# The pool half of an output projection in seven-product form, between the plain quarters of its other half

## The chip, the cores and the metric

The kernel runs on one core of one Trainium2 chip. The time is device microseconds (us) of one execution; the median of three runs of the kernel before is 957.45 us (957.39 to 957.48). Engines are named as in the profile: PE is the matrix engine (PEld its weight loads), DVE, ACT and POOL the vector, scalar and general engines, SP the engine that issues most transfers.

## The reference

One decoder layer in float32, for 256 tokens of width 2048:

```
h = RMSNorm(x)
[b, c, xt, v] = h @ W_in                      # 2048 -> 4 x 1024
y_conv = b * causal_depthwise_conv3(c * xt)
y_pool = scale * per-group-linear(trailing_mean_w(v) - v)
x = x + concat(y_conv, y_pool) @ W_out        # 2048 -> 2048
x = x + relu(RMSNorm(x) @ W_up)^2 @ W_down    # 2048 -> 8192 -> 2048
out = RMSNorm(x)
```

## The kernel before

Weights stream from memory in pieces of 1 MB (128 x 2048 floats: four k-tiles of 128 rows by 512 columns) into four raw slots `w_raw`. Every matrix product is made of three: the operands are split in a high part (ACT copies into a rounded type, `w_hi`) and a low part (DVE subtracts, `w_lo`); high x high, low x high and high x low are summed in PSUM. So each weight piece costs one ACT and one DVE operation, and PE can begin with it when its high part is there (semaphore `hi_ready`) and finish when the low part is (`lo_ready`). There are four split buffers: piece g may be split only when PE is through with piece g - 4 (`chunk_used`).

PE works through: eight blocks of w_in (512 columns each, four pieces), with the small products of the pool between block 5 and 6 (`pool_job`); four blocks of w_out (`row_block`, lines 484 to 508), tokens as rows, each 4 pieces x 24 matmuls of 512 columns; two leading blocks of w_up; and then a loop in which each turn takes one block of w_up and one half of a slice of w_down. The pool half of w_out's rows comes first in each block, the conv half second. The pool results are scaled and split on ACT and DVE behind each pool job (line 792, line 1025), the conv results behind blocks 6 and 7 of w_in (`b_block`, line 1191: ACT takes half of the block's sum out of PSUM, DVE adds the other half, line 982, and multiplies twice, lines 1011 and 1194).

The w_down part is already in a form with seven products instead of eight: a 2 x 2 arrangement of token halves, k halves and column halves, where some products take sums of activations (`part_0`, `part_1`) and sums of weight quarters. `term` (line 588) makes one such product of 12 matmuls; `fold` (line 1264) adds or subtracts its PSUM bank into x on DVE, and some products go on in a bank from which an earlier one has been folded. The weight sums are made in memory buffers `sums` (in `mix_mem`): SP loads a base quarter (`load_sum_base`), POOL lets a transfer accumulate a second onto it (t3, `make_t3`, line 388), adds a third with a tensor operation (t2, line 396), and accumulates two more sums by transfer (t1 into a raw slot, t4, lines 402 and 404).

Each engine runs its own list in order and waits on semaphores; nothing is reordered. The order is written out by hand. A transfer is issued when its engine comes to it, so a wait on SP's or POOL's list holds back all transfers behind it.

At the end RMSNorm is made by token halves: ACT sums squares, DVE makes the reciprocal root, both scale quarters of x, and eight stores of 256 KB go out.

## Time and profile before

| | |
|---|---|
| median of three runs | 957.45 us |
| the profiled execution's own time | 957.97 us |
| its span, first to last instruction | 956.2 us |
| PE busy (matmul) | 943.8 us, 99% |
| DVE, ACT, POOL busy | 797.3, 533.2, 125.3 us |
| mean granted clock of PE | 0.997 of full speed |
| moved by transfers | 240.99 MB, 252 GB/s |

The span is shorter than the time by what lies around the program. Matmuls are pipelined: one of 512 columns is shown with about 390 ns, but the next starts after about 227, so what a group costs is read from start to start.

### The profile page before, as it was taken

Reading aid. Unit: us, or ns where it says so; the run is one execution under the profiler, and the core shown is the slowest. Engines: PE = TensorE matmul, PEld = TensorE weight load, DVE = VectorE, ACT = ScalarE, POOL = GpSimd, SP = SyncE. Lnnn points to the kernel's source line nnn. Section 1 sums busy time; section 2 is a strip of 40 time slices with the busy share of each in tenths; the row PEclk is TensorE's granted clock in tenths of the full one; section 3 lists DMA queues with packets and bytes.
Section 4 is the critical chain, followed back from the end, with each engine's and each line's share of the span. In section 5 each row is a group of like instructions: output and inputs, shape, how many; then the busy total and the mean of one; then the engine's idle time right before and its main releaser. Section 6 shows DMA issues by size and latency. Waiting matters only on the chain.

```text
span 956.2 us, 12035 instructions
## 1 busy us (share of the span) xinstructions
PE 943.8 (99%) x4908; PEld 812.2 (85%) x4908; DVE 797.3 (83%) x619; ACT 533.2 (56%) x427; POOL 125.3 (13%) x69
## 2 busy tenths in 40 slices
PE   9999999999999999999999999999999999999995
PEld 8888888888888888888888888888888888888884
DVE  6697778665556599899989989989998998999897
ACT  7744335344444576475666557556555755656464
POOL 0000000000000203202030330203212030211200
PEclk9999999999999999999999999999999999999998
DMA  9966452655456599898989989898988989899682
GB/s 335 410 224 224 177 202 87 237 199 197 178 176 223 196 290 282 284 259 275 318 264 295 266 271 279 281 318 244 315 247 270 296 286 312 234 321 241 231 239 101
DMA packets 36195, 240.99 MB, mean 252 GB/s; under 512 B 4016, under 2 KB 4144, under 8 KB 7856
## 3 DMA queue, kind: packets, MB, share of 16 engines
q1 hardware_dynamic: 29088, 190.46, 51.1%
q0 software_dynamic: 6624, 48.24, 26.2%
q10 hardware_dynamic: 432, 1.57, 0.4%
q8 instruction: 37, 0.61, 0.2%
q14 instruction: 14, 0.11, 0.0%
HBM read 238.16 MB, written 2.10 MB: 251 GB/s over the span
## 4 chain that ended last, share of the span: by engine, by line
PE 98%; DMA 1%; DVE 0%; ACT 0%; DVEq 0%; issue 0%
PE ps L412 37%; PE ps L415 19%; PE ps L597 10%; PE ps L595 10%; PE ps L601 10%; PE ps L494 9%; PE ps L638 2%; PE ps L644 1%; DMA first<-params 1%; PE ps L437 0%; PE ps L480 0%; DVE x L1412 0%; PE ps L436 0%; PE ps L439 0%; PE ps L468 0%; ACT cross L715 0%
## 5 line engine op out<-in xcount | busy, mean ns | idle before, releaser
L412 PE MATMUL ps<-act_a,w_hi 128*128 128x512 f32 x1536 | 367.2, 390 | 1.4 <-ACT w_hi L742 1.4
L412 PEld LDWEIGHTS ps<-act_a,w_hi 128*128 128x128 f32 x1536 | 285.0, 188 | 58.4 <-DVE act_a L1025 1.5
L1241 DVE TENSOR_TENSOR w_lo<-w_raw,w_hi 128x2048 fp32r<-128x2048 f32 x120 | 327.8, 2732 | 2.1 <-ACT w_hi L818 1.2
L818 ACT ACTIVATE w_hi<-w_raw 128x2048 fp32r<-128x2048 f32 x120 | 229.3, 1913 | 52.7 <-PE ps L601 45.0
L415 PEld LDWEIGHTS ps<-act_a,w_lo 128*128 128x128 f32 x1536 | 198.4, 191 | 8.4
L415 PE MATMUL ps<-act_a,w_lo 128*128 128x256 f32 x1536 | 201.3, 283 | 0.0
L975 DVE TENSOR_TENSOR w_lo<-w_raw,w_hi 128x2048 fp32r<-128x2048 f32 x52 | 118.5, 2290 | 60.3 <-ACT w_hi L681 59.6
L597 PE MATMUL ps<-w_hi,act_b 128*128 128x512 f32 x420 | 164.2, 391 | 0.0
L595 PE MATMUL ps<-w_hi,act_b 128*128 128x512 f32 x420 | 164.0, 390 | 0.0
L681 ACT ACTIVATE w_hi<-w_raw 128x2048 fp32r<-128x2048 f32 x52 | 98.9, 1912 | 64.3 <-PE ps L415 39.0
L818 ACT ACTIVATE w_hi<-mix_mem 128x2048 fp32r<-128x2048 f32 x45 | 86.0, 1912 | 86.2 <-PE ps L415 86.2
L1241 DVE TENSOR_TENSOR w_lo<-mix_mem,w_hi 128x2048 fp32r<-128x2048 f32 x45 | 103.1, 2290 | 35.3 <-ACT w_hi L818 34.9
L396 POOL TENSOR_TENSOR mix_mem<-mix_mem,w_raw 128x2048 f32<-128x2048 f32 x15 | 85.0, 5664 | 265.2 <-DMA w_raw<-w_quads 241.7
L601 PE MATMUL ps<-w_lo,act_b 128*128 128x512 f32 x420 | 112.2, 389 | 0.0
L601 PEld LDWEIGHTS ps<-w_lo,act_b 128*128 128x128 f32 x420 | 78.8, 188 | 16.4
L597 PEld LDWEIGHTS ps<-w_hi,act_b 128*128 128x128 f32 x420 | 79.1, 188 | 15.0
L595 PEld LDWEIGHTS ps<-w_hi,act_b 128*128 128x128 f32 x420 | 79.1, 188 | 14.7
L386 POOL DMA_DIRECT2D mix_mem<-w_quads x30 | 26.2, 874 | 364.1 <-DMA mix_mem<-w_quads 257.4
L1271 DVE TENSOR_TENSOR x<-x,ps 128x512 f32<-128x512 f32 x105 | 71.4, 680 | 1.2 <-PE ps L601 0.5
L494 PE MATMUL ps<-w_hi,act_b 128*128 128x512 f32 x256 | 68.7, 390 | 0.0
L494 PEld LDWEIGHTS ps<-w_hi,act_b 128*128 128x128 f32 x256 | 47.8, 188 | 9.7
L832 ACT ACTIVATE cross<-ps 128x1024 f32<-128x1024 f32 x16 | 16.4, 1025 | 54.6 <-PE ps L415 54.6
(100 smaller groups left out, 474.6 us busy)
## 6 DMA issues: line engine op xcount, KB each, us to landing
w_raw<-w_stream SPq DMA_DIRECT2D x108, 1024.0 KB, 6.3
w_raw<-w_quads SPq DMA_DIRECT2D x49, 1024.0 KB, 8.1
mix_mem<-w_quads POOLq DMA_DIRECT2D x30, 1024.0 KB, 9.3
mix_mem<-w_quads SPq DMA_DIRECT2D x15, 1024.0 KB, 4.8
w_raw<-w_quads POOLq DMA_DIRECT2D x15, 1024.0 KB, 10.4
w_raw<-w_stream SPq DMA_DIRECT2D x16, 256.0 KB, 7.7
x<-x_rows SPq DMA_DIRECT2D x2, 1024.0 KB, 17.2
out<-x SPq DMA_DIRECT2D x7, 256.0 KB, 2.7
```

The lines of the kernel that those rows point to most:

```text
L396: pool.tensor_tensor(out=sums[d % 2], in0=sums[d % 2], in1=w_raw[:, 2, :], op=ALU.add)\
L412: return pe.matmul(ps[:, bank, :], weights_hi, act, start=first, stop=False)
L415: return pe.matmul(ps[:, bank, 0:S], weights_lo, act[:, 0:S], start=False, stop=last)
L494: mm = pe.matmul(ps[:, NT * parity + t, :], a[:, at:at + P], cols, start=first and i == 0, stop=last and i == 2)
L595: pe.matmul(to, quads[:, quad, k, 0:P], weights_of(w_hi, g, k), start=first and k == 0, stop=False, skip_group_check=not first)
L597: pe.matmul(to, quads[:, quad, k, P:2 * P], weights_of(w_hi, g, k), start=False, stop=False, skip_group_check=not first)
L601: mm = pe.matmul(to, quads[:, quad, k, 0:P], weights_of(w_lo, g, k), start=False, stop=k == CK - 1, skip_group_check=not first)
L681: act.activation(w_hi[:, c, :], w_raw[:, c, :], ACT.Copy).then_inc(hi_ready, 1)
L818: act.activation(w_hi[:, g % 4, :], raw, ACT.Copy).then_inc(hi_ready, 1)
L975: dve.tensor_tensor(out=w_lo[:, c, :], in0=w_raw[:, c, :], in1=w_hi[:, c, :].bitcast(F32), op=ALU.subtract)\
L1241: dve.tensor_tensor(out=w_lo[:, g % 4, :], in0=raw, in1=w_hi[:, g % 4, :].bitcast(F32), op=ALU.subtract).then_inc(lo_ready, 1)
L1271: dve.tensor_tensor(out=to, in0=to, in1=ps[:, bank, :], op=op).then_inc(folded, 1)
```

## The change

The pool half of w_out is computed in seven products. Its weights are taken as quarters of 512 rows by 512 columns; a unit o is 1024 of the 2048 columns. The list of a unit is eleven pieces (`out_order`): seven products, named s7_t3, a11_b11, n6_t2, a12_b21, s5_t1, a22_t4, n3_b22 after their activation and weight operands, and the four plain quarters of the conv half, a_n0, a_n1, b_n0, b_n1 (24 matmuls each; a and b are the first and second half of the conv rows, n0 and n1 the column halves). The conv activations now lie in `act_a`, the four sums of pool activations (`combo`) in the place where the conv ones were.

For them ACT scales the pool results a second time into plain float buffers (`held`, `cross`), DVE makes the four sums, and both split them. The weight sums are made as in the w_down part; the buffer of unit 0 is the second half of `mix_mem` (free when the convolution is done, `taps` 6), that of unit 1 the first (free when the last w_in block has been used, `value_ready` 2). The transposes of the new x come after a unit or inside the next and now use the banks of the plain quarters. The last pieces of the old streaming loop and the leading w_up blocks get their own lists. At the end, one fold moves behind the root of token half 0, and that half is scaled and stored earlier.

```diff
--- before.py
+++ after.py
+OUT_UNITS = 2
+OUT_ITEMS = 22
+FIRST_UP = FIRST_OUT + 6
+SKIPPED = CHUNKS * FIRST_UP - CHUNKS * FIRST_OUT - OUT_ITEMS
...
+def out_order():
+
+    return [(name, o) for o in range(OUT_UNITS)
+            for name in ("s7_t3", "a11_b11", "a_n0", "n6_t2", "a12_b21", "a_n1", "s5_t1", "a22_t4",
+                         "b_n0", "n3_b22", "b_n1")]
+
+
+OUT = {name: CHUNKS * FIRST_OUT + i for i, name in enumerate(out_order())}
 
...
+        sums_out = (mix_mem[:, u_at:u_at + CHUNK_W], mix_mem[:, 0:CHUNK_W])
+        combos = (4, 5, 6, 7)
+        combo_a, combo_b = val[:, :, 0:P], val[:, :, P:S]
...
+
+            last_in = CHUNKS * (FIRST_OUT - 1)
+            sp.wait_ge(taps, 6)
+            load_out(sums_out[0], 0, 1, 0, out_base_loaded[0])
+            load_out_raw(0, 0, 0, 2, last_in)
+            load_out_raw(1, 0, 1, 2, last_in + 1)
+            load_out_raw(2, 0, 0, 0, last_in + 2)
+            load_out_raw(3, 0, 0, 1, last_in + 3)
+            load_out_raw(0, 0, 0, 3, OUT["a_n0", 0])
+            sp.wait_ge(value_ready, 2)
+            load_out(sums_out[1], 1, 1, 0, out_base_loaded[1])
+            load_out_raw(3, 0, 1, 1, OUT["a12_b21", 0])
+            load_out_raw(1, 0, 1, 3, OUT["a_n1", 0])
+            load_out_raw(2, 1, 0, 0, OUT["s5_t1", 0])
...
+            def add_out(to, o, n, c, added):
+                pool.dma_start(to, w_stream[CHUNKS * (FIRST_OUT + 2 * o + n) + c, :, :],
+                               accum_op=ALU.add).then_inc(added, 16)
+
+            def make_out_t3(o):
+                pool.wait_ge(out_base_loaded[o], 16)
+                add_out(sums_out[o], o, 1, 1, out_t3_added[o])
+
+            make_out_t3(0)
+            for o in range(OUT_UNITS):
+                pool.wait_ge(lo_ready, OUT["s7_t3", o] + 1)
+                pool.wait_ge(raw_loaded[2], 16 * out_raws(2, o, 0))
+                pool.tensor_tensor(out=sums_out[o], in0=sums_out[o], in1=w_raw[:, 2, :], op=ALU.add)\
+                    .then_inc(out_t2_added, 1)
+                if o == 0:
+                    make_out_t3(1)
+                pool.wait_ge(out_t2_added, o + 1)
+                pool.wait_ge(lo_ready, OUT["a11_b11", o] + 1)
+                add_out(w_raw[:, 2, :], o, 1, 0, out_t1_added[o])
+                pool.wait_ge(lo_ready, OUT["n6_t2", o] + 1)
+                add_out(sums_out[o], o, 0, 1, out_t4_added[o])
+
...
             gemm_block(6, act_a, 0)
             gemm_block(7, act_a, 1)
-            for j in range(OUT_BLOCKS):
-                row_block(FIRST_OUT + j, j % 2, 0, turn_after=j - 1 if j else None)
-
...
+            def out_term(which, o, bank, first):
+
+                g = OUT[which, o]
+                to = ps[:, bank, :]
+                if which in ("a11_b11", "a12_b21", "a22_t4"):
+                    tile, t = {"a11_b11": (0, 0), "a12_b21": (CK, 0), "a22_t4": (CK, 1)}[which]
+                    of_hi = [act_b[:, tile + k, P * t:P * (t + 1)] for k in range(CK)]
+                    of_lo = [act_b[:, tile + k, S + P * t:S + P * (t + 1)] for k in range(CK)]
+                    pe.wait_ge(act_ready, 2)
+                else:
+                    nth = ("s7_t3", "s5_t1", "n6_t2", "n3_b22").index(which)
+                    of_hi = [quads[:, combos[nth], k, 0:P] for k in range(CK)]
+                    of_lo = [quads[:, combos[nth], k, P:2 * P] for k in range(CK)]
+                    pe.wait_ge(combo_lo, nth + 1)
+                pe.wait_ge(hi_ready, g + 1)
+                for k in range(CK):
+                    pe.matmul(to, of_hi[k], weights_of(w_hi, g, k),
+                              start=first and k == 0, stop=False, skip_group_check=not first)
+                    pe.matmul(to, of_lo[k], weights_of(w_hi, g, k),
+                              start=False, stop=False, skip_group_check=not first)
+                pe.wait_ge(lo_ready, g + 1)
+                for k in range(CK):
+                    mm = pe.matmul(to, of_hi[k], weights_of(w_lo, g, k),
+                                   start=False, stop=k == CK - 1, skip_group_check=not first)
+                mm.then_inc(chunk_used, 1)
+
+            def out_plain(which, o):
+
+                g = OUT[which, o]
+                second, n = which[0] == "b", int(which[-1])
+                tile = 2 * CK + (CK if second else 0)
+                bank = row_bank(n)
+                pe.wait_ge(act_ready, 4 if second else 3)
+                pe.wait_ge(hi_ready, g + 1)
+                for k in range(CK):
+                    for at in (0, S):
+                        for t in range(HALVES):
+                            pe.matmul(ps[:, bank + t, :], act_a[:, tile + k, at + P * t:at + P * (t + 1)],
+                                      weights_of(w_hi, g, k), start=not second and k == 0 and at == 0,
+                                      stop=False)
+                pe.wait_ge(lo_ready, g + 1)
+                for k in range(CK):
+                    for t in range(HALVES):
+                        mm = pe.matmul(ps[:, bank + t, :], act_a[:, tile + k, P * t:P * (t + 1)],
+                                       weights_of(w_lo, g, k), start=False,
+                                       stop=second and k == CK - 1)
+                last = which == "b_n1" and o == OUT_UNITS - 1
+                mm.then_inc(chunk_used, 1 + (SKIPPED if last else 0))
+
...
+            pe.wait_ge(summed, turn(FIRST_OUT - 2) + 1)
+            for o in range(OUT_UNITS):
+                if o:
+                    pe.wait_ge(folded_out, out_folds(o - 1, "a22_t4"))
+                out_term("s7_t3", o, 1, True)
+                if o:
+                    pe.wait_ge(folded_out, out_folds(o - 1, "n3_b22"))
+                out_term("a11_b11", o, 0, True)
+                if o:
+                    pe.wait_ge(act_ready, 4 + 1)
+                else:
+                    pe.wait_ge(summed, turn(FIRST_OUT - 1) + 1)
+                out_plain("a_n0", o)
+                if o:
+                    turn_x(1)
+                pe.wait_ge(folded_out, out_folds(o, "a11_b11"))
+                out_term("n6_t2", o, 0, False)
+                out_term("a12_b21", o, 2, True)
+                if o:
+                    pe.wait_ge(act_ready, 4 + 2)
+                out_plain("a_n1", o)
+                pe.wait_ge(folded_out, out_folds(o, "n6_t2"))
+                out_term("s5_t1", o, 0, False)
+                out_term("a22_t4", o, 1, False)
+                out_plain("b_n0", o)
+                pe.wait_ge(folded_out, out_folds(o, "s5_t1"))
+                out_term("n3_b22", o, 0, False)
+                out_plain("b_n1", o)
+                if o == 0:
+                    turn_x(0)
+
...
+                act.wait_ge(raw_loaded[c], 16 * lead_raws(t, c))
+                hi_of(ITEM["up", t, c], w_raw[:, c, :])
+
+            combo_split(0, combo_a)
+            split(7, 0)
+            combo_split(1, combo_b)
+            combo_split(2, combo_a)
+            combo_split(3, combo_b)
+            split(7, 1)
+            split(7, 2)
+            take_block(6, 0)
+            split(7, 3)
+            act.wait_ge(out_t3_added[0], 16)
+            hi_of(OUT["s7_t3", 0], sums_out[0])
+            out_hi("a11_b11", 0)
+            conv_hi(0)
+            out_hi("a_n0", 0)
+            take_block(7, 1)
...
+            act.wait_ge(out_t3_added[1], 16)
+            hi_of(OUT["s7_t3", 1], sums_out[1])
+            square_turned(0)
+            out_hi("a11_b11", 1)
+            out_hi("a_n0", 1)
+            turned_hi(0)
...
-            act.wait_ge(folded, fold_count(d, "a22_t4"))
-            square_half(1, 0, before + 7)
 
             def scale_rows(t):
                 act.wait_ge(r_ready, 2 + t + 1)
@@ -957,10 +1188,12 @@
                     xj = x[:, t, BLOCK_COLS * j:BLOCK_COLS * (j + 1)]
                     act.activation(xj, xj, ACT.Copy, scale=r_tok[:, t:t + 1]).then_inc(out_by_act, 1)
 
+            scale_rows(0)
+            act.wait_ge(folded, fold_count(d, "a22_t4"))
+            square_half(1, 0, before + 7)
             act.wait_ge(half_updated, 2)
             square_half(1, 3, before + 8)
             root(3, 1, 2)
-            scale_rows(0)
             scale_rows(1)
...
+            dve.wait_ge(pool_scaled, 2)
+            combo(0, dve.tensor_tensor(out=combo_a, in0=held[:, :, 0:P], in1=held[:, :, P:S],
+                                       op=ALU.subtract))
+            combo_low(0, combo_a)
+            split(7, 0)
+            combo(1, dve.tensor_tensor(out=combo_b, in0=cross[:, :, P:S], in1=held[:, :, P:S],
+                                       op=ALU.subtract))
+            combo(2, dve.scalar_tensor_tensor(out=combo_a, in0=held[:, :, 0:P], scalar=-1.0,
+                                              in1=combo_b, op0=ALU.mult, op1=ALU.subtract))
+            combo_low(1, combo_b)
+            combo_low(2, combo_a)
+            combo(3, dve.scalar_tensor_tensor(out=combo_b, in0=combo_a, scalar=-1.0,
+                                              in1=cross[:, :, 0:P], op0=ALU.mult, op1=ALU.subtract))
+            combo_low(3, combo_b)
+            split(7, 1)
+            split(7, 2)
+            add_halves(turn(6), 0, IN_CROSSES - 1)
+            b_block(0)()
+            split(7, 3)
+
...
+            out_sum_lo("s7_t3", 0)
+            out_lo("a11_b11", 0)
+            conv_lo(0)
+            out_lo("a_n0", 0)
+            add_halves(turn(7), 1, IN_CROSSES)
+            b_block(1)()
+            out_sum_lo("n6_t2", 0)
+            conv_lo(1)
+            for t in range(HALVES):
+                dve.wait_ge(x_rows_loaded[t], 16)
+            out_fold("s7_t3", 0)
+            out_fold("a11_b11", 0)
+            out_lo("a12_b21", 0)
+            out_lo("a_n1", 0)
+            out_fold("n6_t2", 0)
+            out_lo("s5_t1", 0)
+            out_fold("a12_b21", 0)
+            out_sum_lo("a22_t4", 0)
+            out_lo("b_n0", 0)
+            out_lo("n3_b22", 0)
+            out_fold("s5_t1", 0)
+            out_fold("a22_t4", 0)
+            out_lo("b_n1", 0)
+            add_rows(0)
+            out_sum_lo("s7_t3", 1)
+            out_fold("n3_b22", 0)
+            out_lo("a11_b11", 1)
+            out_lo("a_n0", 1)
+            add_rows(1)
+            turned_lo(0)
+            out_sum_lo("n6_t2", 1)
+            out_fold("s7_t3", 1)
+            out_fold("a11_b11", 1)
...
             half_mean(0, 6)
-            fold("a22_t4", d, bank_b(d), 1, 0, ALU.add)
             times_g(0, 0, 1, 4)
             token_rms(2, 0, 1)
+            fold("a22_t4", d, bank_b(d), 1, 0, ALU.add)
+            scale(0, 3)
             dve.wait_ge(half_done, 1)
             update(1)
             times_g(0, 1, HALVES, 7)
             half_mean(1, 8)
-            scale(0, 3)
+            scale(0, 2)
             token_rms(3, 1, 2)
             scale(1, 3)
             scale(1, 2)
-            scale(0, 2)
```

POOL's list from the start of its weight sums, before (the names are buffers; brackets hold the semaphores waited for). These four are the first turn of the w_down part:

```order
L383 MEMSET mix_mem 128x8x2 [waits pool_w_ready]
L386 DMA mix_mem<-w_quads 128x2048 [waits sum_base_loaded0]
L396 TENSOR_TENSOR mix_mem<-mix_mem,w_raw 128x2048 [waits raw_loaded2,lo_ready]
L386 DMA mix_mem<-w_quads 128x2048 [waits sum_base_loaded1]
L386 DMA w_raw<-w_quads 128x2048 [waits lo_ready,t2_added]
```

And after, where two turns for w_out stand in front of it:

```order
L463 MEMSET mix_mem 128x8x2 [waits pool_w_ready]
L466 DMA mix_mem<-w_stream 128x2048 [waits out_base_loaded0]
L477 TENSOR_TENSOR mix_mem<-mix_mem,w_raw 128x2048 [waits raw_loaded2,lo_ready]
L466 DMA mix_mem<-w_stream 128x2048 [waits out_base_loaded1]
L466 DMA w_raw<-w_stream 128x2048 [waits lo_ready,out_t2_added]
L466 DMA mix_mem<-w_stream 128x2048 [waits lo_ready]
L477 TENSOR_TENSOR mix_mem<-mix_mem,w_raw 128x2048 [waits raw_loaded2,lo_ready]
L466 DMA w_raw<-w_stream 128x2048 [waits lo_ready,out_t2_added]
L466 DMA mix_mem<-w_stream 128x2048 [waits lo_ready]
L488 DMA mix_mem<-w_quads 128x2048 [waits sum_base_loaded0]
```

The accumulate for unit 1, which waits for `out_base_loaded1`, stands ahead of the two for unit 0 (into `w_raw`: t1, into `mix_mem`: t4).

DVE's list at the end of block 7 and the start of w_out, before (L975 is a low part, L982 to L1194 the last block of w_in, L1018 the conv's low part, L996 a finished row block added to x):

```order
L982 TENSOR_TENSOR val<-ps,cross 128x1024 [waits cross_ready]
L1011 TENSOR_TENSOR val<-val,first 128x1024 [waits summed]
L1194 TENSOR_TENSOR val<-val,mix_mem 128x1024 [waits normed]
L1018 TENSOR_TENSOR act_b<-val,act_b 128x4x256 [waits act_hi_ready,value_ready]
L975 TENSOR_TENSOR w_lo<-w_raw,w_hi 128x2048 [waits hi_ready,act_ready]
L975 TENSOR_TENSOR w_lo<-w_raw,w_hi 128x2048 [waits hi_ready,x_rows_loaded1,x_rows_loaded0]
L975 TENSOR_TENSOR w_lo<-w_raw,w_hi 128x2048 [waits hi_ready] x2
L996 TENSOR_TENSOR x<-ps,x 128x2x512 [waits chunk_used]
```

And after (L1208 is block 7's last low part, L1445 are those of s7, a11, a_n0 and n6, L1215 to L1416 the last block, L1240 the conv's low parts, L1498 the folds of s7 and a11):

```order
L1208 TENSOR_TENSOR w_lo<-w_raw,w_hi 128x2048 [waits hi_ready]
L1445 TENSOR_TENSOR w_lo<-mix_mem,w_hi 128x2048 [waits hi_ready]
L1445 TENSOR_TENSOR w_lo<-w_raw,w_hi 128x2048 [waits hi_ready]
L1240 TENSOR_TENSOR act_a<-val,act_a 128x4x256 [waits act_hi_ready,value_ready]
L1445 TENSOR_TENSOR w_lo<-w_raw,w_hi 128x2048 [waits hi_ready,act_ready]
L1215 TENSOR_TENSOR val<-ps,cross 128x1024 [waits cross_ready]
L1231 TENSOR_TENSOR val<-val,first 128x1024 [waits summed]
L1416 TENSOR_TENSOR val<-val,mix_mem 128x1024 [waits normed]
L1445 TENSOR_TENSOR w_lo<-mix_mem,w_hi 128x2048 [waits hi_ready]
L1240 TENSOR_TENSOR act_a<-val,act_a 128x4x256 [waits act_hi_ready,value_ready]
L1498 TENSOR_TENSOR x<-x,ps 128x512 [waits x_rows_loaded1,chunk_used,x_rows_loaded0,act_ready]
L1498 TENSOR_TENSOR x<-x,ps 128x512 [waits folded_out,chunk_used]
```

Three low parts and a conv low part now stand ahead of the last block's sum, and the two folds behind all of it.

ACT's list from the second pool job on, before (L792 scales the pool result, L681 makes a high part) and after (L948 and L952 scale it twice, L965 splits a sum, L850 makes a high part of block 6 or 7):

```order
L792 ACTIVATE act_b<-val,first 128x256 x3
L681 ACTIVATE w_hi<-w_raw 128x2048 [waits chunk_used,raw_loaded0]
L681 ACTIVATE w_hi<-w_raw 128x2048 [waits chunk_used,raw_loaded1]
```

```order
L948 ACTIVATE act_b<-val,first 128x256 x3
L952 ACTIVATE cross<-val,first 128x256 x4
L965 ACTIVATE act_b<-val 128x4x128 [waits combo_ready]
L850 ACTIVATE w_hi<-w_raw 128x2048 [waits chunk_used,raw_loaded0]
L965 ACTIVATE act_b<-val 128x4x128 [waits combo_ready] x3
L850 ACTIVATE w_hi<-w_raw 128x2048 [waits chunk_used,raw_loaded1]
```

The high parts of block 7's first two pieces now stand behind sums that DVE makes.

## Rows read from the trace of the kernel before

**Rows 1.** Page: busy time, share and instructions of each engine.
```profile
PE 943.8 (99%) x4908; PEld 812.2 (85%) x4908; DVE 797.3 (83%) x619; ACT 533.2 (56%) x427; POOL 125.3 (13%) x69
```
**Rows 2.** Chain that ended last, in order of time: start us, us, what.
```profile
191.45 27.23 PE ps L494 x120
```
**Rows 3.** Timeline of PE, one w_down product: start, us, engine, line, operation.
```profile
335.17 0.39 PE L595 MATMUL ps<-w_hi,act_b 128*128 128x512 f32 x1
...
337.89 0.39 PE L412 MATMUL ps<-act_a,w_hi 128*128 128x512 f32 x1
```
**Rows 4.** Timeline of all engines, blocks 6 and 7 of w_in.
```profile
146.56 1.71 ACT L792 ACTIVATE act_b<-val,first 128x256 fp32r<-128x256 f32 x4 [1.36 <-DVE val L982]
...
155.25 1.90 ACT L681 ACTIVATE w_hi<-w_raw 128x2048 fp32r<-128x2048 f32 x1
...
158.34 3.38 DVE L1179 SCALAR_TENSOR_TENSOR mix_mem<-mix_mem,first 128x256 f32<-128x256 f32 x8
...
174.59 0.63 PE L412 MATMUL ps<-act_a,w_hi 128*128 128x512 f32 x2
```
**Rows 5.** Groups by line and form: count, busy us, mean ns, idle before.
```profile
L1271 DVE TENSOR_TENSOR x<-x,ps 128x512 f32<-128x512 f32 x105 | 71.4, 680 | 1.2 <-PE ps L601 0.5
...
L843 ACT ACTIVATE act_b<-cross 128x512 fp32r<-128x512 f32 x24 | 14.3, 627 | 13.2 <-DVE cross L1377 4.9 <-DVE cross L1306 4.6 <-DVE cross L1369 1.9
```
**Rows 6.** Timeline of all engines, end of block 7.
```profile
191.49 1.03 ACT L687 ACTIVATE cross<-ps 128x1024 f32<-128x1024 f32 x1 [3.59 <-PE ps L415]
...
192.54 1.23 DVE L982 TENSOR_TENSOR val<-ps,cross 128x1024 f32<-128x1024 f32 x1 [2.33 <-ACT cross L687]
...
195.06 1.22 DVE L1194 TENSOR_TENSOR val<-val,mix_mem 128x1024 f32<-128x1024 f32 x1
```
**Rows 7.** Timeline of POOL and DVE, two of POOL's fifteen weight sums.
```profile
325.22 4.63 POOL L396 TENSOR_TENSOR mix_mem<-mix_mem,w_raw 128x2048 f32<-128x2048 f32 x1 [23.54 <-DVE w_lo L1241]
...
440.72 5.32 POOL L396 TENSOR_TENSOR mix_mem<-mix_mem,w_raw 128x2048 f32<-128x2048 f32 x1 [16.05 <-DMA w_raw<-w_quads]
441.46 0.68 DVE L1271 TENSOR_TENSOR x<-x,ps 128x512 f32<-128x512 f32 x1
442.06 6.12 DVE L1241 TENSOR_TENSOR w_lo<-w_raw,w_hi 128x2048 fp32r<-128x2048 f32 x1
...
448.70 2.28 DVE L1241 TENSOR_TENSOR w_lo<-w_raw,w_hi 128x2048 fp32r<-128x2048 f32 x1
```
**Rows 8.** Page: POOL's transfer queue (packets, MB, share); transfers, median us to landing.
```profile
q0 software_dynamic: 6624, 48.24, 26.2%
...
mix_mem<-w_quads SPq DMA_DIRECT2D x15, 1024.0 KB, 4.8
...
out<-x SPq DMA_DIRECT2D x7, 256.0 KB, 2.7
```
**Rows 9.** Timeline of POOL, its first issues of accumulating transfers.
```profile
329.79 0.87 POOL L386 DMA_DIRECT2D mix_mem<-w_quads  x1
333.68 0.85 POOL L386 DMA_DIRECT2D w_raw<-w_quads  x1 [3.02 <-DVE w_lo L1241]
342.06 0.86 POOL L386 DMA_DIRECT2D mix_mem<-w_quads  x1 [7.53 <-DVE w_lo L1241]
```
**Rows 10.** Transfers issued at 329.79, 333.68 and 342.06: KB, us to landing.
```profile
mix_mem<-w_quads POOLq DMA_DIRECT2D x1, 1024.0 KB, 8.0
...
w_raw<-w_quads POOLq DMA_DIRECT2D x1, 1024.0 KB, 12.2
...
mix_mem<-w_quads POOLq DMA_DIRECT2D x1, 1024.0 KB, 11.6
```
**Rows 11.** Stretches of the tail (us, engines' busy, PEclk, DMA share, GB/s); the stores.
```profile
946.00:947.00 1.00, 0.13 (x1) 0.00 (x0) 0.76 (x2) 0.03 (x1) 0.00 (x0) 1.00 0.00 0
949.50:950.00 0.50, 0.00 (x0) 0.00 (x0) 0.46 (x2) 0.42 (x2) 0.00 (x0) 0.82 0.41 156
...
948.94 4.39 SPq L357 DMA_DIRECT2D out<-x  x7
```

327 lines of the change are left out of this document (221 added, 106 removed).

## The prediction, made before the changed kernel was run

> **What bounds the kernel now.** I read the page's busy times first: the array is at work in 943.8 of 956.2 us [rows 1], so nothing is won by hiding work, and time goes only where the array has fewer columns to stream or has to wait. The chain of waits says the same in order of time: the four blocks of w_out run from 191.3 on without a gap, 120 matmuls in 27.23 us, 0.2269 us each [rows 2]. One seven-product quarter of the MLP, 12 matmuls, takes 335.17 to 337.89, 2.72 us [rows 3]. The question is therefore whether every input of the new sequence is there when the array comes to it. I put the changed order, engine by engine, against the durations below and looked for the inputs that are late. Times count from the span's start.
>
> **The saving.** Each half of the columns loses one of eight pool products: 2 x 12 matmuls, 2 x 2.72 = **-5.44 us**. The transposes are four groups as before, worth nothing.
>
> **Work I cost at nothing.** Six more weight pieces are split (ACT and DVE), and 6 MB more are read. The cover is the array: a unit of 11 pieces takes 7 x 2.72 + 4 x 5.44 = 40.8 us, the MLP's loop splits 11 pieces per turn too, with four up-projection pieces in place of the conv ones, and the array does not stop there [rows 1]. Without this cover a piece would cost its 2.28 us on DVE [rows 7].
>
> **Block 6 to 7, +0.55 (0 to 1.0).** ACT scales the pool result a second time, two groups of four, 1.71 each [rows 4]. The first pushes everything behind it, the second is what DVE now waits for ahead of the convolution, which ends at 163.5 instead of 158.34 + 3.38 = 161.7. Then combo 0 (0.68, and 0.63 on ACT, as rows of that size) [rows 5] stands before the split of block 7's first piece: 164.8 to 166.7, which was 155.25 to 157.15. Its low part, three more combos and their splits follow before ACT reaches the second piece, 173.2 to 175.1. The array wants that at 174.59 [rows 4].
>
> **Unit 0, the first product of the second group, +3.35 (0 to 4.25).** Block 7 ends at 191.9 now. The array takes s7 and a11 (to 197.4) and a_n0 (to 202.8); n6 then needs a11 folded out of its bank. On DVE the fold stands far back. From 175.1 on it makes the low parts of block 7's second and third piece (to 179.7), the sum and two products of block 6 (to 183.5), the low parts of the fourth piece (185.8), s7 (188.1), a11 (190.4), conv (191.6) and a_n0 (193.9), then the block's sum (to 195.1) and two products of 1.22 to 1.23 [rows 6]. Between them falls POOL's weight sum T2, 4.63 us when nothing stands in its way [rows 7]. The trace shows that it and a DVE operation with two SBUF operands exclude each other: a low part that began 1.3 us after POOL ran 6.12 us instead of 2.28 and ended 2.1 us after POOL, while a fold from PSUM beside it took its usual 0.68 [rows 7]. T2 may start at 188.1 but DVE is in a11's low part then; I let POOL in at 193.9, when DVE reads PSUM, until 198.6. The two products end at 200.95, n6's low part at 203.25, conv's second at 204.75, two folds of 0.68 [rows 5] at 206.1. n6 starts at 206.2 for 202.8. With no exclusion the folds are done by 202.5 and it costs nothing.
>
> The Trainium skill ("SBUF — State Buffer", section "SBUF: two separate sides") has whichever of the two starts first keep the ports for its whole instruction. If POOL wins them already at 190.4, a_n0 itself starts 2.35 late and n6 1.9 more, 4.25 by the same rows; no row here shows POOL waiting between two such DVE operations, so this is only the upper end.
>
> **Unit 0, the sums for s5 and a22, +12.1 (6.0 to 13).** This is the term that decides. POOL's queue holds, after T2, the accumulate for unit 1 (t3), and only then t1 and t4 of unit 0. That t3 waits for its base, and the base's buffer is free only when the last w_in product is made, 200.95. SP's load takes 4.8 [rows 8]: 205.8. So POOL issues t3, t1, t4 at 206.0, 206.9 and 207.7, about 0.87 each [rows 9], although T2 had freed t1's operand at 198.6. The landings: the first of three such transfers took 8.0 us from its issue at 329.79, the next, issued at 333.68 with the first under way, 12.2, the third, at 342.06, 11.6 [rows 9, 10]: they landed at 337.8, 345.9 and 353.7, so 8.1 and 7.8 apart. Here: t3 214.0, t1 222.1, t4 229.9. ACT's split of 1.9 makes s5 startable at 224.05 and a22 at 231.9. The array would be there at 217.1 and 219.8 (206.2 + two products, a_n1, s5). s5's wait lies inside a22's: 231.9 - 219.8 = 12.1.
>
> The lower bound comes from the page: 46 accumulates hold 26.2% of 16 engines' span [rows 8], 956.2 x 0.262 / 46 = 5.45 us each. With that spacing t4 lands at 224.9 and a22 is 7.0 late; below it, 6.0 allows a second of error in the landing.
>
> The Trainium skill ("DMA: Bandwidth & Descriptors", section "Issuing engines are not separate DMA queues") says that transfers of all issuing engines run on the same 16 engines and interleave. SP issues two more loads at 208.4 and 210.7, in front of t1 and t4, and by that rule they come out of the sums' share: 229.9; without it 224.9. The 8.1 and 7.8 against 5.45 bear the rule out.
>
> **Then +0.5 and +3.1.** a22's eight high matmuls last 1.8 us, its low part on DVE 2.28 from the same moment: +0.5. In unit 1, T2 comes right as DVE goes into a fold, so POOL has the ports and a11's low part ends 2.1 us behind it; behind that stand a_n0's low part, the row sum (1.23) and the scaled transposes that a_n0 has to wait for, because the transposes lie in its banks. From a22's start Z: s7's low part ends Z + 14.15, T2 Z + 18.8, then 20.95, 23.25, 24.5, 26.2; the array is at a_n0 at Z + 23.1. +3.1 (0 with no exclusion: 22.3). Everything later in the unit has slack, and the two MLP blocks behind it find their weights split.
>
> **The end, -1.2 (-2.0 to +0.5).** Eight stores of 256 KB go out in one bunch from 948.94 [rows 11] and take the end's last 7 us. Now token half 0 is scaled before half 1 is complete: by the same durations in the new order three of its stores leave from 946.5 on, the fourth at 949.3. DVE's last scale hardly moves (a fold comes 0.7 later, two scales earlier); half the bytes are gone by then, and the last store lands after its median 2.7 [rows 8] instead of with the bunch.
>
> **Sum.** -5.44 + 0.55 + 3.35 + 12.1 + 0.5 + 3.1 - 1.2 = +12.96 on the profiled execution's 957.97 (span 956.2 and 1.77 around it): 970.9. That execution stands 0.52 above the runs' median, so 970.4.
>
> **Rivals.** *Lighter queue:* the accumulates follow each other at 5.45, +7.9, 965.4. For it speaks the page's share, against it the three landings. *No exclusion:* POOL's sums slip in without holding DVE. Then the base starts at 197.6, t4 lands at 226.5, a22 is 12.0 late against 216.4, and 3.35 and 3.1 go: +6.4, 963.9. Against it stands the 6.12. *A cold array:* in the tail the granted clock was still 1.00 as the last matmul ended in 946 to 947, and 0.82 in 949.5 to 950, on its way to the lower level, 1.2 GHz [rows 11]. The wait before s5 would be 6.9 us, so the array may start again at that level. There 12 matmuls cost 2.72 more; s5's lie within a22's wait, a22 and part of b_n0 would not: +3 to +6, 974 to 976. The skill's "TensorE: Matmul & The Clock Gate" (Part 1) has the array return to full clock once it has been busy again, which would be during s5 and cost nothing; no run here shows a restart. *Sums in time (the other side):* transfers issued together land together, each 8.0 after its own issue: t4 at 215.7, its split at 217.7, before 219.8, and the 12.1 and 0.5 vanish. It decides from a landing of t4 before about 218. That gives 957.8 with both exclusions and 951.4 without, middle 954.6. For it speaks that t3 alone lands in 8.0; against it that no two accumulates here landed less than 7.8 apart. That the seven products are not really made is out: the order shows 24 matmuls fewer.
>
> **Chances.** Forecast 0.45 (966.5 to 974 by its own terms), lighter queue 0.20, no exclusion 0.13, cold array 0.12, sums in time 0.10. What a measurement can tell from no change is 0.2%, 1.9 us. Of the last case 0.06 is faster and 0.04 the same; all else is slower, 0.90. The range leaves out the last case and the far end of the cold one: 960.5 to 976.
>
> **What would show it.** The array idle some 7 us before s5 and some 5 before a22 of unit 0, the first put down to the DMA into w_raw, the second to the one into mix_mem; three POOL issues within 2 us behind an idle POOL; 0.5 in block 7; about 3 at n6 and at unit 1's a_n0, with a DVE low part of 5 to 6 us beside each POOL sum; the MLP loop unchanged. I am wrong if t1 is issued before t3, if t4 lands before 218, or if the array has no gap between 191 and 300.

## The result and the profile after

The changed kernel takes 970.98 us (median of four runs, 969.63 to 971.23), the kernel before 957.42 in the same comparison: a ratio of 1.0137, with an interval of 1.0125 to 1.0149. It is slower by 13.6 us; 970.4 was predicted. The profiled execution has a span of 969.0 us, 12.8 more than before.

First the page's row for PE: 24 instructions fewer than in [rows 1], as the saving has it, and 22.9 us of the span in which the array has nothing, 10.5 more than before.

```profile
PE 946.1 (98%) x4884; PEld 811.5 (84%) x4884; DVE 831.5 (86%) x647; ACT 549.2 (57%) x445; POOL 140.5 (14%) x77
```

What the array waited for (cause, us in total, times, longest):

```profile
PE ps L655 <- ACT w_hi L961: 6.7, 2, 5.4
PE ps L676 <- DVE act_a L1247: 2.2, 1, 2.2
PE ps L655 <- DVE x L1498: 2.0, 1, 2.0
PE ps L676 <- DVE val L1215: 1.7, 1, 1.7
```

In [rows 2] the four blocks of w_out had no gap. Apart from the start, the tail and 0.2 us in block 7 the stops lie in w_out; from 290 to 950 us the array is busy throughout. Here is where the stops lie, on the timeline of PE (start, us, what; in brackets the idle time and its releaser):

```profile
190.83 0.40 PE L655 MATMUL ps<-w_hi,act_b 128*128 128x512 f32 x1
...
198.14 3.93 PE L676 MATMUL ps<-w_hi,act_a 128*128 128x512 f32 x16 [1.68 <-DVE val L1215]
...
205.87 0.80 PE L655 MATMUL ps<-w_hi,act_b 128*128 128x512 f32 x1 [1.99 <-DVE x L1498]
...
209.37 1.09 PE L661 MATMUL ps<-w_lo,act_b 128*128 128x512 f32 x4
...
224.00 0.77 PE L655 MATMUL ps<-w_hi,act_b 128*128 128x512 f32 x1 [5.35 <-ACT w_hi L961]
...
230.79 0.47 PE L655 MATMUL ps<-w_hi,act_b 128*128 128x512 f32 x1 [1.34 <-ACT w_hi L961]
...
256.37 5.53 PE L676 MATMUL ps<-w_hi,act_a 128*128 128x512 f32 x16 [2.16 <-DVE act_a L1247]
261.73 1.98 PE L682 MATMUL ps<-w_lo,act_a 128*128 128x512 f32 x8
```

A product of 12 matmuls that is followed at once takes 2.72 us as in [rows 3]. I measure from start to start, so that what the array drains at a stop counts too. a_n0 starts at 198.14 for 196.29, 1.85 late, and n6 at 205.87 for 203.58, 2.29 late. n6's first eight matmuls take 3.5 us instead of 1.8 (205.87 to 209.37). s5's turn is at 218.48 and it starts at 224.00; it runs until 229.45 (a22's start, 230.79, less the idle 1.34), 2.7 longer than a product needs. In unit 1 a_n0 is 2.33 late and its first 16 matmuls take 5.4 us, not 3.6 (256.37 to 261.73).

Two stretches of these (us, busy time of the engines, then PEclk): the granted clock is 0.50, the lower level of 1.2 GHz, through s5, and 0.59 in the first part of a_n0 in unit 1.

```profile
224.00:229.00 5.00, 5.00 (x12) 3.77 (x12) 2.77 (x2) 0.26 (x1) 0.00 (x0) 0.50 1.02 295
256.40:260.00 3.60, 3.60 (x10) 2.82 (x11) 3.50 (x4) 3.19 (x2) 0.86 (x1) 0.59 0.98 262
```

The rows that answer to [rows 7] and [rows 9], on the timelines of POOL and DVE:

```profile
186.70 4.63 POOL L477 TENSOR_TENSOR mix_mem<-mix_mem,w_raw 128x2048 f32<-128x2048 f32 x1 [18.33 <-DVE w_lo L1445]
205.71 0.88 POOL L466 DMA_DIRECT2D mix_mem<-w_stream  x1 [14.38 <-DMA mix_mem<-w_stream]
206.31 1.17 POOL L466 DMA_DIRECT2D w_raw<-w_stream  x1
206.84 1.52 POOL L466 DMA_DIRECT2D mix_mem<-w_stream  x1
...
187.72 5.77 DVE L1445 TENSOR_TENSOR w_lo<-w_raw,w_hi 128x2048 fp32r<-128x2048 f32 x1 [1.10 <-ACT w_hi L961]
...
245.32 8.16 DVE L1445 TENSOR_TENSOR w_lo<-w_raw,w_hi 128x2048 fp32r<-128x2048 f32 x2 [0.29 <-ACT w_hi L961]
```

POOL's sum T2 starts at 186.70 and a11's low part beside it takes 5.77 us instead of 2.29; in unit 1 two low parts take 8.16, so one of them 5.9. Then POOL has nothing until 205.71, and issues t3, t1 and t4 within 1.2 us, as predicted. Their times to landing, in the order of issue, answer to [rows 10]:

```profile
mix_mem<-w_stream POOLq DMA_DIRECT2D x1, 1024.0 KB, 8.8
...
w_raw<-w_stream POOLq DMA_DIRECT2D x1, 1024.0 KB, 15.6
...
mix_mem<-w_stream POOLq DMA_DIRECT2D x1, 1024.0 KB, 21.9
```

So they land at 214.5, 221.9 and 228.7, where 214.0, 222.1 and 229.9 were forecast. The chain of waits has the same path. Between the end of T2 and POOL's first issue it shows only "issue" time; in it lie DVE's work up to the second gating product (the last multiplication for the second conv half, which ends at 200.6) and SP's load of the base behind it. Then come POOL's issues and t4:

```profile
206.84 21.87 DMA mix_mem<-w_stream
...
228.74 1.92 ACT w_hi L961
```

The end, as in [rows 11]: PE's last quarter of full products starts at 954.73, which in the kernel before was 940.53, 14.2 earlier. The span is only 12.8 longer, so the end gave back 1.4. Before, PE and DVE:

```profile
940.53 0.39 PE L595 MATMUL ps<-w_hi,act_b 128*128 128x512 f32 x1
...
949.60 2.08 DVE L1412 SCALAR_TENSOR_TENSOR x<-x,r_tok,mix_mem 128x512 f32<-128x512 f32 x3
```

After, the same and the stores:

```profile
954.73 0.39 PE L764 MATMUL ps<-w_hi,act_b 128*128 128x512 f32 x1
...
963.73 1.41 DVE L1742 SCALAR_TENSOR_TENSOR x<-x,r_tok,mix_mem 128x512 f32<-128x512 f32 x2
...
959.67 6.14 SPq L437 DMA_DIRECT2D out<-x  x7
...
out<-x SPq DMA_DIRECT2D x7, 256.0 KB, 2.1
```

DVE's last scale ends 10.4 us behind the start of that quarter (965.1 less 954.73) instead of 11.2 (951.7 less 940.53). Seven stores leave within 6.14 us instead of 4.39 and land after 2.1 us in place of 2.7.

### The profile page after: what moved, and what is told of

Same layout as the page of the kernel before. It is cut to its first block, busy times and chain, and to the rows that moved or that the text cites. A ratio compares the mean times of both kernels' runs of the same rounds, so it can differ in the third digit from the quotient of the medians.

```text
span 969.0 us, 12003 instructions
## 1 busy us (share of the span) xinstructions
PE 946.1 (98%) x4884; PEld 811.5 (84%) x4884; DVE 831.5 (86%) x647; ACT 549.2 (57%) x445; POOL 140.5 (14%) x77
## 4 chain that ended last, share of the span: by engine, by line
PE 88%; DVE 4%; DMA 3%; issue 2%; ACT 2%; POOL 1%; DVEq 0%; ACTq 0%; POOLq 0%
PE ps L514 33%; PE ps L517 17%; PE ps L766 10%; PE ps L764 10%; PE ps L770 10%; PE ps L676 2%; DMA mix_mem<-w_stream 2%; PE ps L807 1%; DVE w_lo L1208 1%; PE ps L682 1%; PE ps L813 1%; DVE w_lo L1445 1%; PE ps L661 1%; ACT w_hi L850 1%; PE ps L655 1%
## 5 line engine op out<-in xcount | busy, mean ns | idle before, releaser
L1445 DVE TENSOR_TENSOR w_lo<-w_raw,w_hi 128x2048 fp32r<-128x2048 f32 x144 | 389.9, 2712 | 22.2 <-ACT w_hi L961 21.1
L766 PE MATMUL ps<-w_hi,act_b 128*128 128x512 f32 x420 | 164.2, 391 | 0.0
L764 PE MATMUL ps<-w_hi,act_b 128*128 128x512 f32 x420 | 164.0, 390 | 0.0
L961 ACT ACTIVATE w_hi<-mix_mem 128x2048 fp32r<-128x2048 f32 x51 | 97.6, 1913 | 93.1 <-PE ps L517 86.2
L1445 DVE TENSOR_TENSOR w_lo<-mix_mem,w_hi 128x2048 fp32r<-128x2048 f32 x51 | 116.8, 2290 | 38.9 <-ACT w_hi L961 38.3
L766 PEld LDWEIGHTS ps<-w_hi,act_b 128*128 128x128 f32 x420 | 79.1, 188 | 15.0
L764 PEld LDWEIGHTS ps<-w_hi,act_b 128*128 128x128 f32 x420 | 79.1, 188 | 14.7
L1208 DVE TENSOR_TENSOR w_lo<-w_raw,w_hi 128x2048 fp32r<-128x2048 f32 x28 | 63.9, 2290 | 20.1 <-ACT w_hi L850 19.9
L850 ACT ACTIVATE w_hi<-w_raw 128x2048 fp32r<-128x2048 f32 x28 | 53.1, 1909 | 25.0 <-PE ps L517 21.7
L676 PE MATMUL ps<-w_hi,act_a 128*128 128x512 f32 x128 | 32.2, 406 | 3.8 <-DVE act_a L1247 2.2
L676 PEld LDWEIGHTS ps<-w_hi,act_a 128*128 128x128 f32 x128 | 25.0, 196 | 10.1 <-DVE act_a L1247 2.6
## 6 DMA issues: line engine op xcount, KB each, us to landing
w_raw<-w_quads POOLq DMA_DIRECT2D x15, 1024.0 KB, 10.4
```

The costliest lines, as they stand in the source:

```text
L676: pe.matmul(ps[:, bank + t, :], act_a[:, tile + k, at + P * t:at + P * (t + 1)], weights_of(w_hi, g, k), start=not second and k == 0 and a ...
L764: pe.matmul(to, quads[:, quad, k, 0:P], weights_of(w_hi, g, k), start=first and k == 0, stop=False, skip_group_check=not first)
L766: pe.matmul(to, quads[:, quad, k, P:2 * P], weights_of(w_hi, g, k), start=False, stop=False, skip_group_check=not first)
L850: act.activation(w_hi[:, c, :], w_raw[:, c, :], ACT.Copy).then_inc(hi_ready, 1)
L961: act.activation(w_hi[:, g % 4, :], raw, ACT.Copy).then_inc(hi_ready, inc)
L1208: dve.tensor_tensor(out=w_lo[:, c, :], in0=w_raw[:, c, :], in1=w_hi[:, c, :].bitcast(F32), op=ALU.subtract)\
```

## The experiments

My theory after this profile: t1 and t4 of unit 0 are late because they stand in POOL's queue behind t3 of unit 1, which waits for a load. The exclusion of POOL and DVE costs what is left; the lower clock costs little, because its matmuls stand ahead of other waits. The rivals: the transfers are slow whatever the order, the clock costs all 6 us, the exclusion alone makes the sums late. Line numbers in a run's rows shift by a few with its edit.

**POOL's order alone.**

```diff
 # POOL, units o = 0, 1
     pool.tensor_tensor(... T2 ...)
-    if o == 0: make_out_t3(1)
     add_out(w_raw[:, 2, :], o, 1, 0, out_t1_added[o])
     add_out(sums_out[o], o, 0, 1, out_t4_added[o])
+    if o == 0: make_out_t3(1)
```

> The changed kernel, with one thing moved: on POOL the accumulate t3 of unit 1 stands behind t1 and t4 of unit 0 instead of ahead of them. Theory (t1 and t4 are late only because they stand behind an instruction that waits for unit 1's base): t1 is issued at about 193.5 as soon as a11's low part is made, t4 at about 203 behind n6's low part, and they land by 202 and 216 for an array that is at s5 at 218.5 and at a22 at 221.2. Both stops of unit 0 before s5 (5.4 us) and a22 (1.3 us) go and the slow matmuls of s5 with them; a22 starts at 221.2 in place of 230.8, so 9.6 less: about 961.2 us. The two stops before a_n0 and n6 and the one in unit 1 stay. Rival (the transfers are slow because sums and loads share the 16 DMA engines, whatever their order): t4 lands after 222 all the same, a22 still stops 3 us or more, 965 us or above. Rival (given back): s7 of unit 1 now waits for the later t3, and the gain is under 5 us.

Measured: 958.14 us (957.01 to 958.49, ten runs), ratio to before 1.0003 (0.9994 to 1.0013). 12.8 of the 13.6 us are gone by a moved line. POOL's issues, and the wait that is left in unit 1:

```profile
194.25 0.88 POOL L466 DMA_DIRECT2D w_raw<-w_stream  x1 [2.71 <-DVE w_lo L1445]
203.31 0.86 POOL L466 DMA_DIRECT2D mix_mem<-w_stream  x1 [8.18 <-DVE w_lo L1445]
207.94 0.86 POOL L466 DMA_DIRECT2D mix_mem<-w_stream  x1 [3.78 <-DMA mix_mem<-w_stream]
```

```profile
PE ps L676 <- DVE act_a L1247: 1.0, 1, 1.0
```

t1 leaves at 194.25, t4 at 203.31, and the stops ahead of s5 and a22 are gone; a_n0 and n6 of unit 0 stop as before. The order is the cause of the 12.8. I had expected 961.2. The missing 3 us are in unit 1: its stop is 1.0 instead of 2.2 us and no slow matmuls follow. In the changed kernel a22's low part could be made only after the late landing and the whole row of DVE behind it moved into the next unit: s7's low part of unit 1 ended 13.6 us after a22's start, here 11.9.

What is left includes the lower clock. n6 and the product behind it:

```profile
206.06 0.50 PE L655 MATMUL ps<-w_hi,act_b 128*128 128x512 f32 x1 [1.97 <-DVE x L1498]
...
210.51 0.40 PE L655 MATMUL ps<-w_hi,act_b 128*128 128x512 f32 x1
```

n6 takes 4.45 us instead of 2.72, and here no wait for t4 follows that would swallow the 1.7. The ten executions fall into two groups: four with a mean granted clock of 0.997 took 957.0 to 957.4 us, six with 0.995 or 0.996, the profiled one among them, 958.1 to 958.5.

**DVE's order in unit 0.**

```diff
 # on top of POOL's order; ACT
+out_hi("a_n1", 0)
 conv_hi(1)
-out_hi("a_n1", 0)
 # DVE
 conv_lo(0)
+add_halves(turn(7), 1, IN_CROSSES)
 out_lo("a_n0", 0)
-add_halves(turn(7), 1, IN_CROSSES)
-b_block(1)()
-out_sum_lo("n6_t2", 0)
-conv_lo(1)
 out_fold("s7_t3", 0)
 out_fold("a11_b11", 0)
+out_sum_lo("n6_t2", 0)
 out_lo("a12_b21", 0)
+b_block(1)()
 out_lo("a_n1", 0)
+conv_lo(1)
```

> The kernel with POOL's order changed, and besides in unit 0 on DVE the sum of block 7's halves ahead of a_n0's low part, and the folds of s7 and a11 and the low parts of n6 and a12 ahead of the gating products of the second conv half; on ACT a_n1's split ahead of that half's. Theory (a_n0 and n6 wait only for the place of these operations in DVE's row, 3.5 us of which POOL's sum took): the array is at a_n0 at 196.3 and n6 at 201.8 without a stop, and no slow matmuls follow; 1.85 + 2.29 + 1.71 less, about 955.4 us. a22 would then be wanted at 215.3, and t4 (issued near 202) may land up to 1 us late. Rival (the low parts beside POOL's sum are what is late, whatever the order): n6 still waits 1.5 us or more and the time is within 1.5 us of the run with POOL's order alone, near 961.

Measured: 958.86 us (958.00 to 960.19, ten runs), ratio 1.0014 (1.0004 to 1.0023): no gain. PE and ACT show why:

```profile
196.84 3.79 PE L676 MATMUL ps<-w_hi,act_a 128*128 128x512 f32 x16
...
207.72 3.79 PE L676 MATMUL ps<-w_hi,act_a 128*128 128x512 f32 x16
...
243.97 6.36 PE L676 MATMUL ps<-w_hi,act_a 128*128 128x512 f32 x16 [3.84 <-DVE act_a L1247]
...
227.72 1.92 ACT L961 ACTIVATE w_hi<-mix_mem 128x2048 fp32r<-128x2048 f32 x1 [6.39 <-DMA mix_mem<-w_stream]
```

The stops of unit 0 went as expected (a_n0 at 196.84, a_n1 at 207.72, no brackets). The array ends unit 0 5.6 us earlier than with POOL's order alone (the transposes behind it start at 232.20 for 237.76). But the gating products now end later, the base of unit 1 is loaded behind them, t3 lands only at 227.7, and DVE stands idle for 4.1 us ahead of unit 1's first low part. All of the gain was lost there: 1.15 us of waiting in a11, 3.8 ahead of a_n0, and a_n0's first 16 matmuls at 6.2 us for 3.6. The theory for unit 0 holds, its time does not: I had left out who waits for the instruction that I moved back.

**Both units.**

```diff
 # DVE, on top of unit 0's order
+turned_lo(0)
 out_lo("a_n0", 1)
 add_rows(1)
-turned_lo(0)
```

> As the run with unit 0's order, and besides in unit 1 the low parts of the scaled transposes (turned_lo 0) ahead of a_n0's low part and the row sum on DVE. Theory: a_n0 of unit 1 waits for those four operations because the transposes lie in its banks; two operations of 2.28 and 1.22 us stood ahead of them. They end 3.5 us earlier, the stop of 2.33 us and the 1.74 us of slow matmuls behind it go: 4.1 less, about 951.3 us, which is below the kernel before by 6. Rival (the wait only moves): the low part of a_n0 or the folds before n6 become late by what was won, and the time stays within 1.5 us of the run with unit 0's order, near 955.

Measured: 954.28 us (952.35 to 954.66, five runs), ratio 0.9963 (0.9949 to 0.9977): 4.6 under the run before it, where 4.1 was expected. Unit 0's gain is kept now: the transposes behind it start 5.9 us earlier than with POOL's order alone (231.84 for 237.76), and of that 4.3 are left in the span, the rest went into short stops in unit 1 (0.8, 0.4 and 0.4 us the longest). So the level stays 3 above the 951.3. The profile shows the exclusion from its other side, POOL first, then DVE:

```profile
186.89 6.66 POOL L477 TENSOR_TENSOR mix_mem<-mix_mem,w_raw 128x2048 f32<-128x2048 f32 x1 [18.21 <-DVE w_lo L1445]
...
186.78 2.29 DVE L1445 TENSOR_TENSOR w_lo<-w_raw,w_hi 128x2048 fp32r<-128x2048 f32 x1
188.99 5.64 DVE L1240 TENSOR_TENSOR act_a<-val,act_a 128x1024 fp32r<-128x1024 f32 x1
```

Here a11's low part was already running when POOL's sum was let go. POOL's row grows to 6.66 us: it ends 4.5 after DVE's low part does, as a sum of 4.6 that waited. The next DVE operation with two SBUF operands, 1.22 us elsewhere, takes 5.64 and ends 1.1 after POOL. This is what the Trainium skill says ("SBUF — State Buffer", section "SBUF: two separate sides"): whichever of the two starts first keeps the ports for its whole instruction. The trace agrees on both sides: here DVE's low part kept its 2.29 us and POOL waited, in the changed kernel POOL kept its 4.63 and the low part waited.

**T2 on DVE.**

```diff
 # on top of POOL's order
-pool.tensor_tensor(out=sums_out[o], in0=sums_out[o], in1=w_raw[:, 2, :], op=ALU.add)
 # DVE, behind out_lo("a11_b11", o), with the wait that t1 needs
+dve.tensor_tensor(out=sums_out[o], in0=sums_out[o], in1=w_raw[:, 2, :], op=ALU.add)
```

> The kernel with POOL's order changed, and besides the weight sums T2 of both units made by DVE behind a11's low part instead of by POOL. Theory (POOL's sum and a DVE operation with two SBUF operands exclude each other, so a11's low part beside it took 5.77 and 5.9 us instead of 2.28): DVE has 2.28 us more to do per unit and 3.5 less to wait. a_n0 of unit 0 starts 1.1 us earlier, n6 about 1.5, a_n0 of unit 1 about 1.3; if the shorter stops leave the clock up, the 1.7 us of slow matmuls go twice: 955 to 958 us. Rival (no exclusion, the low part was slow for the loads into the same buffers): it stays near 5.8 us, DVE's row gets 2.28 longer in each unit, and the time is 4 us above the run with POOL's order alone, near 965.

Measured: 953.07 us (952.69 to 953.91, four runs), ratio 0.9956 (0.9939 to 0.9973), 5.1 under POOL's order alone. The 955 to 958 expected were counted from the 961.2 expected for that run; the level came out lower with it. The low part and the sum on DVE, in unit 0:

```profile
187.28 2.29 DVE L1441 TENSOR_TENSOR w_lo<-w_raw,w_hi 128x2048 fp32r<-128x2048 f32 x1
189.59 2.29 DVE L1515 TENSOR_TENSOR mix_mem<-mix_mem,w_raw 128x2048 f32<-128x2048 f32 x1
```

Two operations of 2.29 us replace one of 5.8. The exclusion is shown by its removal: DVE does more and is done earlier, and of the stops only 1.3 us before n6 is left. Of the 5.1 us some 1.7 are n6's matmuls, which run at full clock here; the rest are shorter stops.

**T2 on DVE without POOL's order.** The same edit on the changed kernel, t3 of unit 1 ahead of t1 as it was.

> The changed kernel with POOL's order as it is (t3 of unit 1 ahead of t1 and t4 of unit 0), and T2 made on DVE. With the three runs there are it makes four cases: either change, both, none. Theory (the end of the gating products sets when t3, t1 and t4 are issued, and DVE gets there 1.6 us earlier without the exclusion; the stop of 2.3 us and the 1.7 us of slow matmuls in unit 1 go): t4 lands near 227.1, s5 and a22 of unit 0 still stop, 5.7 less: about 965.3 us. Rival (the exclusion is all that makes the sums late): s5 and a22 stop no more, 953 to 956 us. Rival (unit 0's stops swallow whatever DVE gains, and unit 1's stop was due to the late a22 alone): 969 us or above.

Measured: 966.58 us (965.58 to 967.49, four runs), ratio 1.0092 (1.0077 to 1.0108). With this the four cases are 970.98 (none), 958.14 (POOL's order), 966.58 (T2 on DVE), 953.07 (both): the two changes give 12.8 and 4.4 alone and 17.9 together, so they add up within the runs' spread. The queue's order is the larger cause and the exclusion a second one; neither is the other. PE, and ACT's split of t4:

```profile
222.76 0.77 PE L651 MATMUL ps<-w_hi,act_b 128*128 128x512 f32 x1 [7.15 <-ACT w_hi L957]
...
226.19 1.08 PE L657 MATMUL ps<-w_lo,act_b 128*128 128x512 f32 x4
229.57 0.77 PE L651 MATMUL ps<-w_hi,act_b 128*128 128x512 f32 x1 [2.31 <-ACT w_hi L957]
...
233.01 1.08 PE L657 MATMUL ps<-w_lo,act_b 128*128 128x512 f32 x4
233.93 3.79 PE L672 MATMUL ps<-w_hi,act_a 128*128 128x512 f32 x16
...
227.52 1.91 ACT L957 ACTIVATE w_hi<-mix_mem 128x2048 fp32r<-128x2048 f32 x1 [4.90 <-DMA mix_mem<-w_stream]
```

t4 landed at 227.52, 1.2 earlier than in the changed kernel. Here s5 and a22 stop for 7.15 and 2.31 us and the first eight matmuls of both run at the lower clock (3.4 us for 1.8). a22 takes 4.4 us (229.57 to 233.93), in the changed kernel 3.3, where it waited for its low part; so the slow matmuls of a22 do cost 1.1 us. Without them, by these rows, the run would be near the 965.3 expected.

**The loads behind the sums.**

```diff
 # SP, behind the load of unit 1's base
+sp.wait_ge(out_t4_added[0], 16)
```

> The changed kernel with POOL's order as it is, and SP's loads from the one behind unit 1's base on issued only when t4 of unit 0 has landed, so that the three sums have the DMA engines to themselves. Theory (loads and sums share the engines, and alone the sums follow each other at about 5.5 us): t4 lands near 224 instead of 228.7, a22 starts 4 to 4.7 us earlier, about 966.5 us; the delayed loads are wanted by n3 and b_n1 8 us later and still in time. Rival (a sum takes 7 to 8 us whatever else runs): t4 lands where it did, 971 us. Rival (the delayed loads come late for n3 and the units behind): above 971.

Measured: 964.65 us (964.02 to 966.94, five runs), ratio 1.0081 (1.0067 to 1.0095), 6.3 under the changed kernel, where 4 to 4.7 were expected. The sums, in the order of issue (205.76, 206.35, 206.89), to landing:

```profile
mix_mem<-w_stream POOLq DMA_DIRECT2D x1, 1024.0 KB, 7.8
...
w_raw<-w_stream POOLq DMA_DIRECT2D x1, 1024.0 KB, 12.1
...
mix_mem<-w_stream POOLq DMA_DIRECT2D x1, 1024.0 KB, 16.5
```

They land at 213.6, 218.5 and 223.4: 4.9 apart, where they were 7.4 and 6.8 apart with two loads of SP among them. So the page's share of 5.45 us a sum, which I had given 0.20, is about what they take alone, and the loads make the rest. That agrees with the Trainium skill ("DMA: Bandwidth & Descriptors", section "Issuing engines are not separate DMA queues"): the queues share the engines. a22 starts 5.3 us earlier (225.45 for 230.79), and the rest of the 6.3 came in unit 1, where a_n0 stopped for 1.5 us instead of 2.2 and ran at full clock.

**The array kept busy.**

```diff
 # PE, changed kernel; n = 7, 8, 30, 17 and 9 ahead of the five waits
+for _ in range(n):
+    pe.matmul(ps[:, 3, :], act_b[:, 0, 0:P], act_b[:, 0, :], start=True, stop=True)
```

> The changed kernel, with matmuls added whose product (in a bank that nothing else uses there) is never read, just ahead of the five waits: 7 before a_n0, 8 before n6, 30 before s5, 17 before a22 of unit 0 and 9 before a_n0 of unit 1, sized to end 0.2 to 0.4 us before the input comes. The array then doesn't stop and should not fall to the lower clock. Theory (the slow matmuls at n6 and s5 lie inside the wait for t4, only those at a_n0 of unit 1 cost): all products at 0.227 us a matmul, a22 starts where it did, 1.7 less: about 969.2 us. Rival (the slow matmuls are part of the loss wherever they stand: 1.7 + 2.7 + 1.7): about 964.8 us. Rival (the added matmuls themselves are in the way): 971 or above.

Measured: 970.96 us (970.12 to 971.64, four runs), ratio 1.0143 (1.0127 to 1.0158): no difference to 970.98. The stretch of s5 now, and on PE's timeline a22's start and a_n0 of unit 1:

```profile
224.00:229.00 5.00, 4.98 (x22) 3.79 (x21) 2.30 (x2) 0.00 (x0) 0.00 (x0) 1.00 1.03 311
```

```profile
231.74 0.47 PE L655 MATMUL ps<-w_hi,act_b 128*128 128x512 f32 x1 [0.88 <-ACT w_hi L972]
...
257.30 3.92 PE L676 MATMUL ps<-w_hi,act_a 128*128 128x512 f32 x16
261.06 1.98 PE L682 MATMUL ps<-w_lo,act_a 128*128 128x512 f32 x8
```

The clock is 1.00 from 190 to 270 us, and the rival with 6 us is out: the 4.4 us of slow matmuls at n6 and s5 cost nothing, because a22 waited for t4 all the same. The 1.7 that I had expected from unit 1 is there in the trace (a22's start to the end of a_n0: 31.1 us, in the changed kernel 32.8), but in this execution t4 was split 0.95 later, and in the time of the runs nothing is left of it. Whether that 1.7 can be had alone, and whether the added matmuls themselves hold t4 back (the third expectation), stays open.

**The end alone.** The kernel before, with the end's order of the changed one (the last part of the diff).

> The kernel before, with the end alone in the order of the changed kernel (token half 0 scaled and stored ahead of half 1, the fold of a22 behind the norm of half 0); the pool half of w_out as it was. Theory: the end gives 1.4 us, as the traces have it (from the last quarter of the multiplications on, the changed kernel runs 14.2 us behind the one before, its span is only 12.8 longer): about 956.1 us. About half of it would be DVE's last scale ending 0.7 us earlier, the rest a lighter last bunch of stores. Rival (the end gains nothing by itself, the 1.4 comes from elsewhere, as the earlier first matmul of that profile): 957.5 us, no difference.

Measured: 956.49 us (956.00 to 956.95, eleven runs), ratio 0.9990 (0.9981 to 0.9999): 0.9 us gained. It is less than the 1.4 of the two traces, and near the -1.2 of the forecast. The spans alone gain 1.3 (954.3 for 955.6, medians); what lies around the span is 0.4 longer in this run, and why is open.

**Two refinements of the best.**

```diff
 # on top of T2 on DVE and POOL's order; first run: unit 0
-conv_lo(1)
 out_fold("s7_t3", 0)
 out_fold("a11_b11", 0)
+conv_lo(1)
 # second run, instead: unit 1, turned_lo(0) ahead of a_n0's low part, as above
```

> The kernel with POOL's order changed and T2 made on DVE, and besides in unit 0 the folds of s7 and a11 ahead of the low part of the second conv half. Theory: the only stop that is left in w_out, 1.3 us before n6 of unit 0, waits for the fold of a11, which stands 1.22 us too far back: 1.2 less, about 951.8 us. Rival (the second conv half becomes late, or the stop goes to the place of another input): 953 us, no difference.

> The kernel with POOL's order changed and T2 on DVE, and besides the low parts of the scaled transposes ahead of a_n0's low part and the row sum in unit 1, as in the run with both units. Theory (the stop in unit 1 is gone already in the kernel with T2 on DVE): no difference, 953.1 us within 0.7. Rival (a wait of up to 0.8 us is left there in part of the executions): 952.3 us.

Measured: 953.38 us (952.92 to 953.85, five runs), ratio 0.9956 (0.9942 to 0.9970), and 952.96 us (952.48 to 953.73, five runs), ratio 0.9953 (0.9940 to 0.9967). Neither differs from 953.07, where 951.8 was expected of the first and no difference of the second. In the first the stop at n6 shrank from 1.3 to 0.4 us, and 0.8 appeared at a_n0 of unit 1. The kernel with POOL's order and T2 on DVE is the version that beats both others: 4.5 us under the kernel before, 17.9 under the changed one.

## Why the prediction was right, step by step

| step | predicted | in the traces |
|---|---|---|
| 24 matmuls fewer | -5.44 | -5.44 |
| first matmul (not part of the change; in the run with the end alone it starts at 5.86) | 0 | -0.93 (5.94 for 6.87) |
| block 6 to 7 (from the first matmul to s7) | +0.55 | +0.47 (184.89 for 184.43) |
| a_n0 and n6 of unit 0 | +3.35 | +4.14 (1.85 + 2.29) |
| s5 and a22 of unit 0 | +12.1 | +11.3 |
| a22's low part | +0.5 | +0.6 |
| a_n0 of unit 1 | +3.1 | +4.1 (2.33, and 1.74 of slow matmuls) |
| the end | -1.2 | -1.4 |
| sum | +12.96 | +12.8 |

Block 7 stops where it was forecast, ahead of its second piece (0.2 us idle before 174.02).

*The deciding term* came as argued and for the reason argued: POOL's issues at 205.71 to 206.84 for 206.0 to 207.7, the landing of t4 1.2 us before the forecast. That it is the order was shown by moving one line. The 11.3 is 230.79 less 219.47, where n6's start and the products between would have the array. Two of the signs that I named did not come in their size: the array stands idle 5.4 us before s5 and 1.3 before a22, not 7 and 5, since slow matmuls of n6 and s5 fill 4.4 us of the same wait. The sum of all is set by t4's landing. That the total comes within 0.6 us of the forecast is in part luck: this term came out 0.8 smaller, the two around it 0.8 and 1.0 larger, and the -0.93 of the first matmul belongs to the profiled executions and not to the change.

*The step that was wrong in its detail* is the first stop. I let POOL's sum in at 193.9, between two DVE operations, and found one stop at n6. It started at 186.70, since s7's low part was done at 186.6 and DVE then stood idle for 1.1 us until ACT had split a11; so the low part of a11 paid, everything behind it on DVE was late, and a_n0 stopped first. That is near the case that I had as the upper end, POOL ahead of DVE with 4.25 for both stops; 4.14 came. Which of the two is first differs between executions and matters little: in the run with the loads behind the sums DVE was, POOL's row read 6.68 us, and a_n0 and n6 still stopped for 1.5 and 2.0. So POOL does get the ports between two such DVE operations, which no row had shown. My sum for n6 had also a slip of 0.25: n6's low part at 203.25 and a conv low part of 1.22 give 204.5, not 204.75.

*The lower clock* came, at s5, where the rival had it, and in places that it had not named: at n6 after a stop of 2.0 us and in unit 1. The rival priced it at 3 to 6 us, in a22 and b_n0; but a22 ran at full clock behind s5, and in this trace it cost only the 1.7 in unit 1, because what n6 and s5 lost would have been spent waiting for t4 anyway. The run with the busy array shows that for 4.4 of the 6.2 us (1.7 at n6, 2.7 at s5, 1.7 in unit 1). Where no later wait swallows it, it costs: 1.1 in the run with T2 on DVE alone, where a22 itself ran slow, and 1.7 at n6 in the profile of POOL's order alone.

*The lighter queue* was rejected for the right reason: three landings of the trace stood against the page's mean share, and here too loads ran among the sums. Without them the share would have been nearly right, 4.9 for 5.45.

*No exclusion* is out by the low parts of 5.77 and 5.9 us and by the 5.1 us that the sum's move to DVE gave. *Sums in time* is out by the landings. What I held against it was too strong, though: further on in the trace of the kernel before, two accumulates issued at 662.66 and 671.63 took 10.7 and 8.5 us and so landed 6.8 apart, less than the 7.8 that I gave as the least.

The end gained about what was forecast (1.4 in the traces, 0.9 in its own run for 1.2), but not only by the stores: I had DVE's last scale hardly moving, and it ends 0.7 us earlier.

## What to carry to other kernels

When work is added to an in-order queue, list for every wait in it what stands behind the waiting instruction: one transfer of the next unit, queued ahead of two of this unit, cost 12.8 us here, and the move of one line took them away. The w_down part has the same order, and in [rows 9] it holds nothing up: there the next base has been loaded when POOL comes to it. So an order that was harmless in one place has to be checked anew in the next. An operation given to an idle engine isn't free if it shares ports with the busy one: 4.6 us on POOL cost DVE 3.5, doing it on DVE cost 2.3. And a stop is worth removing only with the one behind it: unit 0's order alone won 5.6 us in unit 0 and lost them in unit 1, where the moved products held back a load and the inputs of a_n0 came late; with these moved forward too, most of the gain stayed.

## What the runs showed of the hardware that was not expected

The array fell to the lower clock after short stops, and not every time. After idle times of 1.99 us (n6) and 2.16 us (a_n0 of unit 1) of the changed kernel the first matmuls ran at half speed, after 1.68 us (a_n0 of unit 0) they did not. But in the run with the loads behind the sums n6 came after 1.95 us idle and s5 after 3.47, and both ran at full clock, while a22, after 1.50, fell to the lower one from its second matmul on. In the run with POOL's order n6 fell only from its fourth on. What decides it these runs don't settle.

A row of POOL includes its wait for the ports: the same sum reads 4.63 and 6.66 us, and DVE's conv low part 1.22 and 5.64. A long row of an idle engine may be a wait, not work.
